# The modulation vectors' later products, summed over the contraction chunks on VectorE instead of TensorE

**Profile.** One profiled execution on the slowest core, in us unless ns is written; L12 is line 12 of the kernel. 1 busy time (PEld: TensorE's weight loads), 2 busy tenths in 40 slices (PEclk: granted clock), 3 DMA queues, 4 the chain that ended last, 5 costly groups with the idle time before them and its releaser, 6 DMA issues.

```text
span 2336.2 us, 29500 instructions
## 1 busy us (share of the span) xinstructions
PE 2250.6 (96%) x12168; PEld 1883.0 (81%) x12168; DVE 1029.9 (44%) x1748; ACT 853.3 (37%) x1420; POOL 68.5 (3%) x74
## 2 busy tenths in 40 slices
PE   6999999998999999999999999999999989998998
PEld 4778878786888887777887877788887878998998
DVE  5333333564562334633333352333336554556554
ACT  4322223444463223432222342222234544445443
POOL 0000001000000000100000000000010000001000
PEclk9999999999999999999999999999999997999999
DMA  7543343420122222444334334332234121544553
GB/s 292 207 160 132 144 154 137 178 73 25 55 69 77 95 95 77 144 163 182 124 144 155 110 136 194 149 139 95 84 111 163 61 68 55 189 155 162 172 192 124
DMA packets 63765, 306.12 MB, mean 131 GB/s; under 512 B 6416, under 2 KB 12304, under 8 KB 39440
## 3 DMA queue, kind: packets, MB, share of 16 engines
q1 hardware_dynamic: 53984, 236.95, 28.6%
q10 hardware_dynamic: 9648, 67.29, 7.5%
HBM read 298.97 MB, written 5.24 MB: 130 GB/s over the span
## 4 chain that ended last, share of the span: by engine, by line
PE 70%; DVE 3%; ACT 1%; DMA 1%; issue 1%; DVEq 0%; POOL 0%; ACTq 0%
PE ps L491 20%; PE ps L492 20%; PE ps L493 20%; PE ps L513 2%; PE ps L854 1%; PE ps L728 1%; PE ps L543 1%; DVE w_lo L1449 0%; PE ps L894 0%; PE ps L706 0%; PE ps L903 0%; PE ps L843 0%; PE ps L905 0%; PE ps L736 0%; DMA w_raw<-in_merge 0%
## 5 line engine op out<-in xcount | busy, mean ns | idle before, releaser
L1449 DVE TENSOR_TENSOR w_lo<-w_raw,w_hi 128x1024 fp32r<-128x1024 f32 (+5 forms) x516 | 513.8, 1003 | 836.1 <-ACT w_hi L996 834.8
L996 ACT CAST w_hi<-w_raw 128x1024 fp32r<-128x1024 f32 (+5 forms) x516 | 445.5, 871 | 1127.9 <-PE ps L493 1087.4
L491 PE MATMUL ps<-xn_hi,w_hi 128*128 128x512 f32 (+1 forms) x2208 | 802.6, 364 | 26.8 <-DVE xn_lo L1512 8.3
L492 PE MATMUL ps<-xn_hi,w_lo 128*128 128x512 f32 (+1 forms) x2208 | 789.8, 358 | 0.0
L493 PE MATMUL ps<-xn_lo,w_hi 128*128 128x512 f32 (+1 forms) x2208 | 789.5, 358 | 0.0
L491 PEld LDWEIGHTS ps<-xn_hi,w_hi 128*128 128x128 f32 x2208 | 420.4, 190 | 117.3 <-issue 50.7
L493 PEld LDWEIGHTS ps<-xn_lo,w_hi 128*128 128x128 f32 x2208 | 419.8, 190 | 61.3
L492 PEld LDWEIGHTS ps<-xn_hi,w_lo 128*128 128x128 f32 x2208 | 420.7, 191 | 57.9
L491 PE MATMUL ps<-split_scratch,w_hi 128*128 128x512 f32 (+1 forms) x976 | 352.7, 361 | 0.6 <-DVE split_scratch L1838 0.6
L492 PE MATMUL ps<-split_scratch,w_lo 128*128 128x512 f32 (+1 forms) x976 | 350.8, 359 | 0.0
L493 PE MATMUL ps<-split_scratch,w_hi 128*128 128x512 f32 (+1 forms) x976 | 350.1, 359 | 0.0
(11 more groups left out here) (158 smaller groups left out, 1533.8 us busy)
## 6 DMA issues: line engine op xcount, KB each, us to landing
w_raw<-in_up SPq DMA_DIRECT2D x88, 1024.0 KB, 4.8
ada_w<-in_ada ACTq DMA_DIRECT2D x64, 1024.0 KB, 7.7
w_raw<-in_merge SPq DMA_DIRECT2D x48, 768.0 KB, 4.3
w_raw<-in_dn SPq DMA_DIRECT2D x32, 768.0 KB, 4.8
w_raw<-in_dn SPq DMA_DIRECT2D x32, 640.0 KB, 4.3
w_raw<-in_proj SPq DMA_DIRECT2D x20, 1024.0 KB, 4.8
w_raw<-in_wout SPq DMA_DIRECT2D x16, 512.0 KB, 3.6
w_raw<-in_uk SPq DMA_DIRECT2D x16, 384.0 KB, 3.4
```

Source lines behind the costliest of these rows:

```text
L491: nc.tensor.matmul(out, w_hi, hi, start=first, stop=False)
L492: nc.tensor.matmul(out, w_lo, hi, start=False, stop=False)
L996: nc.scalar.copy(wh[:, u % 2, h, 0:w], raw[:, u % RAW, h, 0:w]).then_inc(hi_ready, 1)
L1449: nc.vector.tensor_tensor(wl[:, u % 2, h, 0:w], raw[:, u % RAW, h, 0:w], wh[:, u % 2, h, 0:w].bitcast(F32), ALU.subtract).then_inc(split_r ...
```

**Old kernel.**

| | before |
|---|---|
| median of three runs | 2332.01 us |
| profiled execution, own time | 2337.96 us |
| its span | 2336.2 us |
| TensorE matmul busy | 2250.6 us (96%) |
| VectorE busy | 1029.9 us (44%) |
| ScalarE busy | 853.3 us (37%) |
| GpSimd busy | 68.5 us (3%) |
| granted TensorE clock, mean | 0.982 |
| chain that ended last, by engine | PE 70%, DVE 3%, ACT 1%, DMA 1% |

**Reference program.**

```python
mx = jnp.split((jax.nn.silu(c) @ ada_w[l] + ada_b[l])[:, None, :], N_MOD, axis=-1)
mc = jnp.split(jax.nn.silu(c_ctx) @ ada_w[l] + ada_b[l], N_MOD, axis=-1)
x = x + 0.5 * mx[2] * swiglu(modulate(rms_norm(x, norm_g[l, 0]), mx[0], mx[1]),
                             ffn_w_in[l, 0], ffn_w_out[l, 0])
...   # the same for ctx; then three mixers (mx[3..5]) and a second FFN (mx[6..8])
```

**Patch.** The four first jobs stay as they are. In a later job VectorE multiplies each of the eight 128 x 512 chunks by the condition's column and adds it to a running sum (one sum for each condition, 16 operations; 8 operations in the last eight jobs, which serve the latent tokens only). These 448 operations are spread evenly over 28 slots (the units after the first two of an FFN, without the last eight) of three FFNs: 12 jobs in the first, 9 in the second, 11 in the third. A slot later TensorE sums over the partitions with a matrix of ones, four products over 256 columns; then ScalarE copies 256 columns, and two transposes turn them. Weights are loaded in quarters of 0.5 MB in four places, the next one when the last operation on a place is done. No job is left in the norms.

```diff
...
+ADA_RANGES = {(0, 0): range(ADA_FIRST, 16), (0, 1): range(16, 25), (1, 0): range(25, ADA_JOBS)}
+ADA_LATENT = ADA_JOBS - 8
+UP_SLOTS = F_HALVES[0] - 2
+SLOTS = UP_SLOTS + DC + F_HALVES[1]
...
+def ada_vs(a):
+    return (0,) if a >= ADA_LATENT else (0, 1)
...
+    slots, number, ends = {}, {}, {}
+    for ffn, jobs in ADA_RANGES.items():
+        ops = [(a, kc, v) for a in jobs for kc in range(DC) for v in ada_vs(a)]
+        first = [-(-s * len(ops) // SLOTS) for s in range(SLOTS + 1)]
+        slots[ffn] = [ops[first[s]:first[s + 1]] for s in range(SLOTS)] + [[]] * DC
+        for s in range(SLOTS):
+            for op in slots[ffn][s]:
+                number[op] = len(number) + 1
+                ends[op[0]] = s
+    return slots, number, ends
...
+        ada_acc = v(SD, "p (b v n) -> p b v n", b=2, v=2)
...
+        def ada_quarter(q):
+            n, h = 2 * ADA_FIRST + q // 2, q % 2
+            return aw[:].rearrange("p a n -> p (a n)")[:, q % 4 * 1024:q % 4 * 1024 + 1024], A["ada"][n][:, 1024 * h:1024 * h + 1024]
+        def job_at(ffn, s, after):
+            for a in ADA_RANGES.get(ffn, ()):
+                if ADA_END[a] + after == s:
+                    return a
+            return None
...
+            def ada_sums(a):
+                pe.wait_ge(ada_added, ADA_NO[a, DC - 1, ada_vs(a)[-1]])
+                pe.wait_ge(mods_ready, a)
+                for g in range(4):
+                    ins = nc.tensor.matmul(ps[32 * g:32 * g + 32, B_ADA, 0:256], ones[:],
+                                           ada_acc[:, a % 2, g // 2, g % 2 * 256:g % 2 * 256 + 256], start=True, stop=True,
+                                           tile_position=(0, 32 * g))
+                ins.then_inc(rows_done, 1)
...
-                for cb in range(4):
+                for cb in range(4 if a < ADA_FIRST else 2):
...
-                    if part == 0 and (a := ADA_AT.get(("up", l, k, 0, 1))) is not None:
-                        ada_job(a)
-                        turn = a
                     for u, q, f, fl in up_units(l, k, part):
                         b = pair_free(q)
                         for h in range(2):
                             half(u, h)
                             feature_tile(u, h, ps[:, b + h, cols], 0, DC, True, True, xnh, xnl, cols
                                          ).then_inc(half_used, 1)
-                            if h == 0 and turn is not None:
-                                ada_turn(turn)
-                                turn = None
-                        if (a := ADA_AT.get(("up", l, k, part, fl))) is not None:
-                            ada_job(a)
-                            turn = a
+                            if h == 0:
+                                turn()
+                        sums()
+                        slot += 1
...
+            def load_quarter(q):
+                act.dma_start(*ada_quarter(q)).then_inc(quarter_loaded[q % 4], 16)
+            def ada_loads(ffn, slot):
+                for a, kc, v_ in ADA_OPS[ffn][slot - 1] if ffn in ADA_OPS and slot else ():
+                    q = 4 * (a - ADA_FIRST) + kc // 2
+                    if kc % 2 and v_ == ada_vs(a)[-1] and q + 4 < 4 * (ADA_JOBS - ADA_FIRST):
+                        act.wait_ge(ada_added, ADA_NO[a, kc, v_])
+                        load_quarter(q + 4)
...
             def ada_stage(a):
-                act.wait_ge(ada_done, 2 * a + 2)
                 act.wait_ge(ada_turned, a)
-                nc.scalar.copy(ada_rows[:], ps[:, B_ADA, :]).then_inc(ada_staged, 1)
-                if ADA_FIRST - 1 <= a < ADA_JOBS - 1:
-                    for n in (2 * a + 2, 2 * a + 3):
-                        act.dma_start(ada_home(n)[0], A["ada"][n]).then_inc(ada_home(n)[1], 16)
+                if a < ADA_FIRST:
+                    act.wait_ge(ada_done, 2 * a + 2)
+                    nc.scalar.copy(ada_rows[:], ps[:, B_ADA, :]).then_inc(ada_staged, 1)
+                else:
+                    act.wait_ge(rows_done, a - ADA_FIRST + 1)
+                    nc.scalar.copy(ada_rows[:, 0:256], ps[:, B_ADA, 0:256]).then_inc(ada_staged, 1)
+                if a == ADA_FIRST - 1:
+                    for q in range(4):
+                        load_quarter(q)
...
+                t = slice(4 * a, 4 * a + 4)
+                if a >= ADA_FIRST:
+                    columns = ps[:, B_ADA, 0:256].rearrange("p (t v h r) -> p v h t r", t=2, v=2, h=2)[:, :, :, :, 0]
+                    into, bias = (w[:, :, t].rearrange("p v (h t) -> p v h t", h=2) for w in (mods, adab))
+                    nc.vector.tensor_tensor(into, columns, bias, ALU.add).then_inc(mods_ready, 1)
+                    return
...
+            def ada_ops(ffn, slot):
+                for a, kc, v_ in ADA_OPS[ffn][slot] if ffn in ADA_OPS else ():
+                    vs = ada_vs(a)
+                    q = 4 * (a - ADA_FIRST) + kc // 2
+                    if kc % 2 == 0 and v_ == 0:
+                        dve.wait_ge(quarter_loaded[q % 4], 16 * (q // 4 + 1))
+                    w, column, total = ada_quarter(q)[0][:, 512 * (kc % 2):512 * (kc % 2) + 512], cz[:, kc, v_:v_ + 1], ada_acc[:, a % 2, v_]
+                    if kc == 0:
+                        if v_ == 0 and a >= ADA_FIRST + 2:
+                            dve.wait_ge(rows_done, a - ADA_FIRST - 1)
+                        ins = nc.vector.tensor_scalar(total, w, column, None, ALU.mult)
+                    else:
+                        dve.wait_ge(ada_added, ADA_NO[a, kc - 1, v_])
+                        ins = nc.vector.scalar_tensor_tensor(out=total, in0=w, scalar=column, in1=total,
+                                                             op0=ALU.mult, op1=ALU.add)
+                    ins.then_inc(ada_added, 1)
...
+                            if ffn in ADA_OPS:
+                                ada_ops(ffn, slot + c)
...
-                        hidden(u, q, f, fl, cols, turned)
-                        turned = ADA_AT.get(("up", l, k, part, fl))
+                        hidden(u, q, f, fl, cols, job_at((l, k), slot, 2))
+                        ada_ops((l, k), slot)
...
```

More of the change, by code:

```diff
@@ L124, in unit_plan @@
     return marks, units
-def ada_plan():
[L130 to L143, removed]
+ADA_RANGES = {(0, 0): range(ADA_FIRST, 16), (0, 1): range(16, 25), (1, 0): range(25, ADA_JOBS)}
[4 more added lines that the diff above has]
+    return (0,) if a >= ADA_LATENT else (0, 1)
+def ada_plan():
+    slots, number, ends = {}, {}, {}
[8 more added lines that the diff above has]
+    return slots, number, ends
 MARKS, UNITS = unit_plan()
-ADA_AT = ada_plan()
+ADA_OPS, ADA_NO, ADA_END = ada_plan()
 MEANS = [2 * DIFF_HD, Q_RANK, KV_RANK]
@@ L178, in build @@
         ada_rows = sb("ada_rows", [P, 512])
+        ones = sb("ones", [P, 32])
         rope_d = sb("rope_d", [P, 2, SEQ])
@@ L275, in build @@
         acc_ready = sem("acc_ready")
-        ada_loaded = [sem(f"ada_loaded{k}") for k in range(2 * ADA_FIRST + 2)]
+        ada_loaded = [sem(f"ada_loaded{k}") for k in range(2 * ADA_FIRST)]
+        quarter_loaded = [sem(f"quarter_loaded{k}") for k in range(4)]
+        ada_added = sem("ada_added")
+        rows_done = sem("rows_done")
         ada_done = sem("ada_done")
@@ L342, in ada_home @@
         def ada_home(n):
-            if n < 2 * ADA_FIRST:
-                return first_homes[n], ada_loaded[n], 16
-            return aw[:, n % 2, :], ada_loaded[2 * ADA_FIRST + n % 2], 16 * ((n - 2 * ADA_FIRST) // 2 + 1)
+            return first_homes[n], ada_loaded[n], 16
+        ada_acc = v(SD, "p (b v n) -> p b v n", b=2, v=2)
[7 more added lines that the diff above has]
+            return None
         def evac(l, name):
@@ L546, in row, with x_norm @@
                 ins.then_inc(rb_ready, 1)
-            def x_norm(d, cols, a=None):
+            def x_norm(d, cols):
                 tiles = range(cols.start, cols.stop, P)
@@ L560, in x_norm @@
                 part(acc, True)
-                if a is not None:
-                    ada_half(a, 0)
                 pe.wait_ge(sq_ready, d + DC)
@@ L567, in x_norm @@
                 row((B_RB, B_RB2)[done["group"] % 2], 0, cols)
-                if a is not None:
-                    ada_half(a, 1)
                 done["chunk"] += DC
@@ L576, in norm_and_pair @@
                 u, q = m["u"], m["q"]
-                a = ADA_AT.get(("pre", l, k))
                 c0 = done["chunk"]
@@ L580, in norm_and_pair @@
                                                                ("down", l, 0, 1) if k == 1 else ("wout", l)]
-                x_norm(before["d"], width(l < DEPTH - 1 or k < 2), a)
+                x_norm(before["d"], width(l < DEPTH - 1 or k < 2))
                 wide = l < DEPTH - 1 or k == 0
@@ L592, in norm_and_pair @@
                 for n, (c, j, h) in enumerate(order):
-                    if a is not None and n == 2 * len(outs):
-                        ada_turn(a)
                     if (j, h) == (0, 0):
```

(75 more changed lines are left out.)

**Estimate beforehand.** The prediction took TensorE to bound the FFNs: 2332 - 38 (27 jobs between FFN units) - 1 (five norm jobs) + 2 (VectorE's lag) = 2295 us, range 2282 to 2312.

**Effect.** The edit saved 1.3% of the run time.

The changed kernel takes 2303.96 us (median of four runs, 2302.19 to 2304.25) against 2330.67 us before (four runs); the ratio is 0.9873, 95% interval 0.9859 to 0.9887, so it is faster by 1.3%. Beside the experiments the kernel before was run 13 times more, from 2324.44 to 2338.75 us, median 2332.56. Its profiled execution (2337.96 us) is one of the long ones, so the two profiled spans differ by 34.0 us, more than the medians.

What follows compares the result with a forecast made beforehand.

Steps and rivals of the forecast that it cites:

- 38 us for the 27 jobs: Between FFN units: each later job costs TensorE about 2.4 us; fewer products and transposes save about 1.4 us, 38 us in all.
- a lag of VectorE: In the FFNs: ScalarE's loads and rounding wait for VectorE's added operations, its loop lags by a few us; charged 2 us.
- The sum of 296 us: On VectorE in the FFNs: 448 added operations over 512 columns at about 0.66 us each, 296 us.
- The way to "slower": First FFN: chained operations take 1.0 us, the loop 12.6 us per unit against 10.9; adds about 60 us; slower had chance 0.04.
- the five jobs in the norms ... is worth 0 to 2 us: Five norm jobs: a half's 1.06 us mostly visible, plus the turn, against 1.0 in an FFN; moving them gains 0 to 2 us.

Runs made afterwards that it cites:

- run 13: Not a run's label but a count: the kernel before, unchanged, was run 13 times more, from 2324.44 to 2338.75 us, median 2332.56.

**Why the prediction was right, and which of its steps was wrong.**

The forecast was 2295 us with a range of 2282 to 2312, and faster; the measured time is 2303.96 us, 1.3% below the kernel before. The direction, the range and the main mechanism held. One step failed, and two terms were off in size.

**The main cause, as forecast.** TensorE bounds the FFNs, and a modulation job between two FFN units costs its full TensorE time. The job's products and transposes cost 2.57 us before and 1.04 us after; the prediction had 2.4 and 1.0. With only these 27 jobs cut down on TensorE, and nothing added to VectorE, the kernel took 2287.44 us against 2332.56: the whole gain and more. The prediction's 38 us for the 27 jobs is 27 x 1.53 = 41 us in the traces.

**VectorE's share is free.** The prediction charged 2 us for a lag of VectorE. With all 448 operations cut from 512 to 16 columns the kernel took 2303.00 us against 2303.96, so the cost of their length can't be told from nothing. The prediction took 0.66 us for one operation from a row whose mean mixed two shapes ("+1 forms"); over 512 columns alone the operation before took 0.75 us, as the new ones do (0.746). The sum of 296 us came out by luck: 56 of the operations are plain multiplications of 0.48 us, and the others overlap a little (seven in 4.73 us). The way to "slower" that the prediction named, operations of 1.0 us that overflow a unit's time, stayed far off: the chained operations follow each other every 0.67 us.

**The step that failed: "the five jobs in the norms ... is worth 0 to 2 us".** It read the 1.06 us of a job's half in the norm as mostly visible time, so that taking the jobs out would pay for placing them in the FFNs, and it gave TensorE's clock no term. In fact the jobs' products cost the norms next to nothing, as they ended inside the waits in four of the five; only their transposes, about 0.5 us a job, were visible, and that was less than the products gave. With TensorE's work of these five jobs nearly removed from the kernel before, it took 2335.95 us, not less than 2332.56 but 0.2% more. The products had filled waits for the norm's scale and its first low part. Without them TensorE stands idle for 2.85 us before the first weight product of four norms, instead of 1.24 to 1.86, and of the first 200 weight products in the five norms 74 start at 1.2 GHz instead of 16. So the change paid 5 x 1.04 = 5.2 us for the moved jobs and 4.9 us in the norms, about 10 us where the prediction had a gain of 1. These 11 us are more than the 9 us by which the forecast was too low; the larger saving in the 27 jobs (3 us) and the free work on VectorE (2 us) gave some back, which leaves about 6 of the 9. The other 3 have no shown cause; the kernel before alone spreads over 14 us. Products that nobody needs, put into the same waits of the changed kernel, brought it to 2288.29 us, with 2 of those 200 products at half clock.

**What stays open.** Of the 15.7 us that the filler gave, some 6 lie in layer 1's attention and merge, far from any filler, in stretches where the granted clock differs from kernel to kernel (0.74 in 30 us of the changed kernel, 0.87 with filler). The length of that stretch runs from 338.9 to 348.5 us over six kernels. It goes with the stretch's own granted clock (0.96 in the two shortest, 0.94 in the longest) and not with the number of slow products in the norms: the kernel before with the norm jobs' products nearly removed has 75 of them and a stretch of 341.4 us. Whether the filler shifts this clock or the timing of the stretch's start does wasn't tried. The kernel before varies by 14 us over its 13 runs, and its mean granted clock varies with it: 0.981 in the longest (2338.75 us), 0.988 in the shortest (2324.44), and nearly in order between. In which part of the kernel that happens isn't shown, as only one execution has a profile.

**What to carry to other kernels.**

When one engine bounds a stage and another idles in it, move what the second can do, and price it at the gap between two of the bounding engine's instructions, not at the busy time of the moved work; here 296 us of VectorE work bought 41 us on TensorE, and cutting their length away again bought nothing. But look at each place the work is taken from: the products that sat in a wait of TensorE were free here and kept its clock up, and moving them to a full stage was paid for twice. By these figures the five norm jobs were better left where they were (an estimate of about 10 us, not run); filler in their place was run and gave 15.7 us, of which 9.6 lie in the norms.

**What the runs showed of the hardware.**

- Work in a norm's waits changed when TensorE's clock fell, and whether it did. In the norm behind the first FFN, with a job's halves in the waits, it was at 1.2 GHz for most of 429 to 432.5 us (granted clock 0.53) and back at 2.4 (0.99) for the weight products from 434.23. Without the job it was at 1.2 GHz (0.50) when they began, and they started 0.43 us apart instead of 0.227. With sixteen product instructions over 256 columns in 1.07 us ahead of a 1.85 us wait it stayed at 2.4 GHz (1.00 over 12 us). The wait's length alone doesn't tell: in the kernel before, two norms had a last wait of 1.86 and 1.85 us, and only behind the second did weight products, eight of them, run at half clock.
- TensorE's useless products in a wait shortened five norms from 144.4 to 134.8 us.
- A multiply-add on VectorE took 0.746 us over 512 columns and 0.230 over 16: worked out from the two, about 1.04 ns a column, and 0.21 us that don't depend on the columns. The Trainium skill, "VectorE: DVE Perf Modes", in its section on the fixed extra latency, gives a two-tensor fp32 addition (N + 151) / 0.96 ns, 691 ns for 512 columns; the two-tensor subtractions of the norm took 0.69 us over that size in the timeline of the changed kernel, in agreement.
